# Rotary combinations ahead of the next weights' low half, sine products ahead of the weight sums, and new orders at the first and the last pair of a projection stage

## What was changed

On POOL, in a pass that finishes a rotated pair, both sine products stand ahead of the t3 sum of the next weights; before, the second stood behind it. On DVE, in such a pass, both cosine products, the first rotation's sum, `u2_of`, `u3_of` and `c22` stand ahead of `lo_t3` of the next pair; before, `lo_t3` stood between the two cosine products. Around the first pair, `c12(0)` and `finish(0)` move ahead of two low halves and two low sums on DVE, and on ACT `taken(0)` moves ahead of `trig(0)`, and `hi_t4(1)` ahead of `trig(1)`. `table_dt_first` moves from pass 4 to pass 2 and `table_dt_rest` from pass 5 to pass 4. After the last pair PE waits for the last rotated tile's copy out of PSUM instead of for the last convolution.

```diff
@@ gpsimd
             for i in range(1, LAST):
-                turning = not tiles[2 * i - 2].conv
-                if turning:
+                if not tiles[2 * i - 2].conv:
                     by_sine(2 * i - 2)
+                    by_sine(2 * i - 1)
                 weight_sum_3(i + 1)
-                if turning:
-                    by_sine(2 * i - 1)
                 weight_sums(i + 1)
@@ scalar
             hi_t2(1)
-            trig(0)
             hi_b21(1)
             act.wait_ge(v_stored, 16)
             act.wait_ge(s1_ready, TH)
             act.activation(s1_hi[:], s1_f[:], ACT.Copy).then_inc(sum_hi_done, 1)
             act.wait_ge(cw_in, 16)
             taken(0)
+            trig(0)
+            hi_t4(1)
             trig(1)
-            hi_t4(1)
@@ vector
             lo_t2(1)
+            c12(0)
+            finish(0)
+            low_sum(2, s1_lo, s1_f, s1_hi)
             lo_b21(1)
-            low_sum(2, s1_lo, s1_f, s1_hi)
-            c12(0)
             lo_t4(1)
             low_sum(3, s4_lo, s4_f, s4_hi)
             for i in range(1, LAST):
                 a, b = tiles[2 * i - 2], tiles[2 * i - 1]
-                if a.conv:
+                if a.conv and i > 1:
                     finish(a.n)
                 if i > 1:
                     c12(i - 1)
                 lo_b22(i)
                 if i == 6:
                     table_sums()
+                if i == 2:
+                    table_dt_first()
                 if i == 4:
-                    table_dt_first()
-                if i == 5:
                     table_dt_rest()
-                if not a.conv:
-                    by_cosine(a.n)
-                lo_t3(i + 1)
-                if b.conv:
+                if a.conv:
+                    lo_t3(i + 1)
                     finish(b.n)
                 else:
+                    by_cosine(a.n)
                     by_cosine(b.n)
                     rotate(a.n)
                 u2_of(i)
                 u3_of(i)
                 c22(i)
-                if not b.conv:
+                if not a.conv:
+                    lo_t3(i + 1)
                     rotate(b.n)
@@ tensor
-            pe.wait_ge(conv_done, totals["c"])
+            pe.wait_ge(rot_kept, totals["r"])
             for k in range(KT):
                 pe.wait_ge(carry.z_lo_done, k + 1 if k < 6 else KT)
```

## The computation

```python
u = rms_norm(x, norm_mix_pre_w)
proj = u @ w_in
z, xbc, dt_raw, q, k, v, gate_ssd, gate_attn = _split(proj, IN_SIZES)
xbc = jax.nn.silu(causal_dwconv(xbc, ssd_conv_w, ssd_conv_b))
q = apply_rope(q, cos, sin)        # t1*c - t2*s, t2*c + t1*s
k = apply_rope(k, cos, sin)
dt = jax.nn.softplus(dt_raw + ssd_dt_bias)
```

## Where the time went without the edit

| what | value |
|---|---|
| runs of the program, median of 3 | 2107.06 us (2103.36 to 2108.91) |
| the profiled execution, its own time | 2109.47 us |
| its span, first to last instruction | 2107.7 us |
| mean granted TensorE clock, share of full speed | 0.983 |
| PE busy, PE weight load busy | 96%, 77% |
| DVE, ACT, POOL busy | 63%, 46%, 28% |

### Its profile

The page is one execution under the profiler, slowest core; times in us unless marked ns, Lnnn a source line. Parts: engine busy times, 40 slices in busy tenths (PEclk is TensorE's granted clock), DMA queues, the critical chain, the costliest instruction groups (busy, mean ns, idle before and its releaser), DMA issues. The chain is left out here.

```text
span 2107.7 us, 27004 instructions
## 1 busy us (share of the span) xinstructions
PE 2015.1 (96%) x9612; PEld 1629.3 (77%) x9612; DVE 1335.5 (63%) x1812; ACT 968.8 (46%) x1815; POOL 598.2 (28%) x445
## 2 busy tenths in 40 slices
PE   6788988979999999999999999999999999999997
PEld 6676877867777777777778888888888888888886
DVE  6768766775675666666643444659877877753523
ACT  5443444444565565565553222435434444343532
POOL 6443234234444444344410000015222222100000
PEclk9899999989999999999999999999999999999999
DMA  4233334363335344443454434321222212455453
GB/s 155 80 106 132 103 107 146 110 206 122 110 114 151 113 152 137 123 140 103 152 193 137 159 140 150 112 80 60 90 90 90 86 63 90 147 173 193 117 145 94
DMA packets 168396, 262.00 MB, mean 124 GB/s; under 512 B 18656, under 2 KB 109152, under 8 KB 168288
## 3 DMA queue, kind: packets, MB, share of 16 engines
q1 hardware_dynamic: 129568, 208.15, 30.9%
q0 software_dynamic: 8368, 30.94, 4.3%
q10 hardware_dynamic: 30352, 21.50, 3.2%
HBM read 191.73 MB, written 63.57 MB: 121 GB/s over the span
## 5 line engine op out<-in xcount | busy, mean ns | idle before, releaser
L2793 DVE TENSOR_TENSOR lt_d_lo<-lt_w_raw,lt_d_hi 128x640 fp32r<-128x640 f32 (+1 forms) x62 | 55.3, 892 | 134.2 <-ACT lt_d_hi L2492 134.0
L1539 POOL TENSOR_TENSOR mx_seg<-mx_seg,mx_cbm 128x1024 f32<-128x1024 f32 x31 | 75.2, 2425 | 171.3 <-ACT mx_seg L1636 171.3
L162 PE MATMUL ps_zg<-z_w,u_hi 128*128 128x512 f32 x256 | 105.1, 410 | 16.1 <-DVE fr_xc L1052 12.3
L162 PE MATMUL ps_zg<-u_hi,g_hi 128*128 128x512 f32 x256 | 108.2, 423 | 0.0
L2492 ACT ACTIVATE lt_d_hi<-lt_w_raw 128x640 fp32r<-128x640 f32 (+1 forms) x62 | 49.1, 792 | 119.5 <-PE lt_ps L164 99.4
L2363 POOL TENSOR_TENSOR lt_t_f<-lt_w_raw 128x512 f32<-128x512 f32 x21 | 29.1, 1387 | 261.7 <-DVE lt_t_lo L2721 260.2
L164 PE MATMUL ps_zg<-z_w,u_lo 128*128 128x512 f32 x256 | 101.3, 396 | 0.0
L164 PE MATMUL ps_zg<-u_hi,g_lo 128*128 128x512 f32 x256 | 100.9, 394 | 0.0
L163 PE MATMUL ps_zg<-z_w,u_hi 128*128 128x512 f32 x256 | 100.8, 394 | 0.0
L163 PE MATMUL ps_zg<-u_lo,g_hi 128*128 128x512 f32 x256 | 100.4, 392 | 0.0
L2450 ACT ACTIVATE lt_t_hi<-lt_t_f 128x512 fp32r<-128x512 f32 x84 | 52.4, 628 | 100.1 <-PE lt_ps L164 61.9
(11 more groups left out here) (553 smaller groups left out, 6640.7 us busy)
## 6 DMA issues: line engine op xcount, KB each, us to landing
lt_w_raw<-in_w_up SPq DMA_DIRECT2D x44, 512.0 KB, 4.7
work<-acs_s SPq DMA_DIRECT2D x32, 512.0 KB, 4.2
lt_sig<-gate_s SPq DMA_DIRECT2D x24, 512.0 KB, 3.6
lt_w_raw<-in_w_down SPq DMA_DIRECT2D x32, 384.0 KB, 3.1
ff_s<-lt_fo SPq DMA_DIRECT2D x21, 512.0 KB, 5.4
tok_s<-fr_xt SPq DMA_DIRECT2D x20, 512.0 KB, 3.2
lt_w_raw<-in_w_down SPq DMA_DIRECT2D x32, 320.0 KB, 2.9
g_raw<-in_w_gate SPq DMA_DIRECT2D x16, 512.0 KB, 6.7
```

The lines of the kernel that those rows point to most:

```text
L162: pe.matmul(dst, s_hi, m_hi, start=first, stop=False, skip_group_check=onto)
L1539: pool.tensor_tensor(seg[:], (carry.a_row[:, 0] if opening else seg[:]), cbm[:].unsqueeze(1).to_broadcast([P, HPG, P]), ALU.mult).then_inc ...
L2793: dve.tensor_tensor(down_w(m)[1][:, 0:n], w_raw[:, m % 2, 0:n], down_w(m)[0][:, 0:n].bitcast(F32), ALU.subtract).then_inc(dw_lo_done, 1)
```

## Expected

PE was taken as the bound behind the first stage; first pair 7.3, pass 2 -2.2, passes 3 and 4 5.0, then 7.2, 6.2, 5.3, end 5.4 gave 34.2 us off 2109.47: 2075.3, or 2073 by the median; range 2061 to 2090.

## Timing with the edit

Faster: a run takes 1.5% less time than it did.

The changed kernel takes 2076.96 us, the median of four runs (2076.08 to 2077.58); the kernel before took 2107.03 beside it. The ratio is 0.9851, with an interval of [0.9835, 0.9867], so some 30 us are gone by the medians and 31 by the ratio. The forecast was 2073.0, with a range from 2061 to 2090: the sign and the range hold, and the value is 4 us too low. The profiled execution took 2077.58, its span 2075.9.

A forecast was written before the change was run, and what follows sets the result against it.

The forecast's parts named there:

- The order in a rotary pass: Passes 3, 5, 9, 12: u3 about 9.2 us after the first sine starts, leaving P6 gaps of 0.9, 0, 0, 1.7.
- the lock-free case: Rotary passes: with two ports instead of a DVE/POOL lock, u3 comes 2.2 us sooner and the total gain is 2.6 larger.
- What is late next: P3 of the pair behind passes 3, 5, 9, 12 waits for DVE's and POOL's alternating work: 2.2, 1.2, 1.7, 2.2 us.
- The dt tables: Second turns of passes 2 and 4: the moved tables delay SiLU, making gaps of 2.2 and 3.0 us.
- The first pair: P6 of pair 1: earlier SiLU and u3 gain 8.5 us, a 3.9 us gap stays, 1.2 off for clock: 7.3.
- The end: After the last pair: mixers start 7.7 us earlier, bound by the last ACT instruction; less 2.3 for clock, 5.4.
- the clock behind the short gaps: PE behind the new gaps: lower clock costs 1.2 us at the first pair, nothing behind gaps of 1.7 to 3.0.
- signs of being wrong: Listed failures: b's copies landing after the first sine, clock under 1.00 after short gaps, DVE behind for more than one pass.
- short gaps bring the clock down: Rival on PE: six gaps of 1.7 to 3.0 us each cost 2.3 more; 19 gained, 2088 us; chance 0.17.
- Nothing late next: Rival: alternation costs DVE less than counted, so the remaining gaps and clock costs go; 52.8 us gained, 2054; chance 0.12.
- slower: Rival: PE's clock does not return between gaps, each product costs 2.34 us more; 20 such products give 2120; chance 0.05.
- an end that moves without the run: Rival: the front's gain is lost again in the mixers, whose loads and tables may be unready; 2100 to 2113; chance 0.06.

The follow-up runs named there:

- sine order undone: Changed kernel with POOL's t3 sum of the next weights back between the two sine products: 2078.31 us, ratio 0.9856.
- c21 ahead: Changed kernel with c21 right behind lo_b11 on DVE in rotary passes, lo_b21 and lo_t4 behind the next `finish`: 2078.17 us, ratio 0.9861.
- spread tables: Changed kernel with the dt table cut into four parts of 2 to 3.5 us, in passes 2 to 5: 2077.88 us, ratio 0.9854.
- c21 with a table split anew: Changed kernel with c21 behind lo_b11 and the dt table in parts of about 4.1, 2.4, 2.4, 2.1 us in passes 2 to 5: 2067.88 us.

## Looking back

### Why the prediction was nearly right

**The order in a rotary pass** was right. u3 ended 9.2 us after the first sine product started (148.75 - 139.57 in pass 3), and the gaps at P6 came as 0.89, 0, 0 and 1.73 us where 0.9, 0, 0 and 1.7 were forecast. That they agree to 0.03 us is luck: in the second profile of the same kernel they are 0.75, 0, 0 and 2.24. That the sum stands beside the second sine is shown by the sine order undone (3.41 against 1.21 us). The rule on the exclusive lock, from the Trainium skill, page "SBUF — State Buffer", section "Who interferes with whom", agrees with it and with the table's `tensor_tensor` beside POOL. The table's `tensor_scalar` has one input in SBUF and was held too (2.37 us instead of 0.29), which the rule as the prediction words it does not cover. Not right was the price of the lock-free case: a sum larger by 2.6 did not come when the sum ran free, because P3 took the wait over.

**What is late next** was right in place, and in size for three of four: 1.96, 0.52, 1.88 and 1.94 at P3, for 2.2, 1.2, 1.7 and 2.2; in the second profile the last was 0.45. The cause named, the queue of low halves and sums between u3 and `finish`, is shown by the version with c21 ahead.

**The dt tables** made gaps of 1.90 and 2.49 where 2.2 and 3.0 were forecast; the spread tables show that it was they.

**The first pair** gave 8.5, as forecast, with a gap of 3.59 for 3.9, and by the mechanism named: SiLU started at 91.16 for 91.1. **The end** gave 8.5 for 7.7, also by the mechanism named: the last ACT instruction of the stage ends at 447.24, and the mixers start 1.37 us behind it, where the forecast had 1.36. ACT's timeline of the changed kernel:

```profile
91.16 1.06 ACT L792 ACTIVATE fr_xc<-fr_xc 128x1024 f32<-128x1024 f32 x1
...
446.18 1.06 ACT L918 ACTIVATE work<-work 128x1024 f32<-128x1024 f32 x1
```

**The step that failed is the clock behind the short gaps.** The text took 1.2 us behind the first pair's gap, half between two bounds, and nothing behind the gaps of 1.7 to 3.0, by the one row with a gap of 1.49 at a clock of 1.00; a clock under 1.00 there was one of its own signs of being wrong. Measured were 2.9 behind the first pair, 1.6 at the turn of pass 2, 1.6 at the turn of pass 4, and 2.7 for 2.3 at the mixers' start: 1.7 + 1.6 + 1.6 + 0.4 = 5.3 us more. These are figures of one execution. From P6 of pair 1 to P1 of pair 2 it took 9.35 us there and 9.08 in one other trace; in the other ten with this order it took 7.8 to 8.1, so the clock cost 1.3 to 1.6, near the 1.2 of the text. The other terms together gave about 1.5 back, 0.8 of it at the end. So the sum was 30.4 at the mixers' start instead of 34.2, and the own time of the profiled execution came out at 2077.58 instead of 2075.3; the other 1.5 us came off behind the stage. The forecast by the median lies lower by another 1.8, because the profile of before had lain 2.4 above its median and that of after lies only 0.6 above.

**The rivals.** That short gaps bring the clock down was true for two of its six in one profile, and for three in the next. Its 19 us had each of them pay 2.3; the gain is larger because most paid nothing and the two that did paid 1.6. The passage that it leaned on, from the Trainium skill, page "TensorE: Matmul & The Clock Gate", section "A second HAM failure mode: psum-queue depth-cycling", has frequent small idles make the clock swing; the runs agree that small gaps can, and add that the same gap may not. Nothing late next, slower, and an end that moves without the run did not come: the mixers started 33.1 us earlier and the profiled execution ended 31.9 earlier.

What stays open is what makes one gap of 1.9 us bring the clock down and another not. No run here set the length of a gap with all else equal.

### What to carry to other kernels

When a long wait on a saturated engine is reordered away, list every place that the wait had hidden, and give each of the new short gaps a share of a clock loss, not none, unless a later wait would take it up. Where two engines alternate, an earlier start of one moves its partner's work onto other operations: a gain in one pass can be swallowed whole by the next, as the table did in pass 4. So before a second edit is judged worthless, look for the wait that took its gain; c21 ahead and the table spread each left the run's time as it was, and c21 with a table split anew gave 9.5 us. The new split without c21 was not run, so what each of the two brings to the 9.5 is not shown.

### What the runs showed of the hardware that was not expected

The granted clock in the 5.3 us behind a wait of PE, counted over the waits of 1.4 us and more from the first pair to the end of the stage in all fourteen traces (the kernel before, the changed one, twelve runs); the mixers' own first wait is not counted:

| gap, us | waits | with a granted clock under 0.9 behind |
|---|---|---|
| 1.49 to 1.79 | 11 | 1 |
| 1.86 to 2.28 | 36 | 14 |
| 2.45 to 3.06 | 7 | 6 |
| 3.56 to 4.28 | 13 | 13 |
| 5.07 to 12.33 | 23 | 23 |

Between 1.77 and 3.06 us both outcomes occur, so the length of the gap alone does not decide there. Two gaps of one program (1.90 and 1.86 us at a turn, 1.88 and 1.87 at P3) had opposite outcomes in two executions.
